# A DRAM-to-DRAM cache copy moved to another stage and cut into 16 transfers, in a hybrid decoder layer

**Profiler page.** How to read it: one execution, slowest core, us unless ns; L and a number is a source line. 1 busy time by engine, 2 the same in 40 slices (tenths; PEclk the granted TensorE clock), 3 DMA queues, 4 the chain that set the end, 5 groups by cost and what they waited for, 6 DMA issues and landing times.

```text
span 2027.7 us, 36353 instructions
## 1 busy us (share of the span) xinstructions
PE 1978.6 (98%) x13585; PEld 1935.2 (95%) x13585; DVE 1101.8 (54%) x1963; ACT 841.0 (41%) x1346; POOL 120.8 (6%) x186
## 2 busy tenths in 40 slices
PE   7999999988999999999989999999999999999997
PEld 6999999988999999999989999999999999999996
DVE  5322563323666765654357666534666644566655
ACT  6332564334344443543354444323444433344443
POOL 2710101110000000110000000000000000000001
PEclk8999999999999999999999999999999999999997
DMA  7997646776554654776754555555555555555452
GB/s 229 236 272 187 161 110 167 192 222 168 133 151 129 166 145 129 203 192 170 190 132 118 152 145 145 151 153 152 145 145 151 152 153 145 146 151 153 125 157 82
DMA packets 545996, 324.71 MB, mean 160 GB/s; under 512 B 12753, under 2 KB 535426, under 8 KB 545272
## 3 DMA queue, kind: packets, MB, share of 16 engines
q1 hardware_dynamic: 520976, 272.14, 50.3%
q0 software_dynamic: 11200, 41.29, 7.0%
q10 hardware_dynamic: 13736, 10.14, 1.7%
HBM read 305.01 MB, written 22.04 MB: 161 GB/s over the span
## 4 chain that ended last, share of the span: by engine, by line
PE 91%; DVE 3%; DMA 2%; ACT 2%; issue 1%; SPq 0%; ACTq 0%; POOL 0%; DVEq 0%; POOLq 0%
PE ps L1641 82%; PE ps L1632 7%; DMA raw<-in_w_in 1%; DVE wlo L1106 1%; PE ps L2193 1%; DMA xtok<-in_x_prompt 1%; PE ps L1854 0%; ACT hH L1002 0%; ACT hf L675 0%; DVE xsq L1494 0%; PE ps L1800 0%; DVE x L1523 0%; ACT whi L632 0%; DMA sg<-merge_gates 0%; DVE hf L1136 0%
## 5 line engine op out<-in xcount | busy, mean ns | idle before, releaser
L1641 PE MATMUL ps<-hH,whi 128*128 128x320 f32 x2752 | 869.6, 316 | 14.1 <-DVE hL L1505 5.1
L1106 DVE TENSOR_TENSOR wlo<-raw,whi 128x1024 fp32r<-128x1024 f32 x504 | 595.1, 1222 | 509.3 <-ACT whi L632 490.9
L1641 PE MATMUL ps<-hH,wlo 128*128 128x320 f32 x2752 | 852.0, 310 | 0.0
L1641 PE MATMUL ps<-hL,whi 128*128 128x320 f32 x2752 | 851.7, 309 | 0.0
L1641 PEld LDWEIGHTS ps<-hH,whi 128*128 128x128 f32 x2752 | 518.7, 188 | 27.7 <-issue 13.0
L632 ACT ACTIVATE whi<-raw 128x1024 fp32r<-128x1024 f32 x253 | 268.0, 1059 | 621.6 <-PE ps L1641 601.3
L1641 PEld LDWEIGHTS ps<-hL,whi 128*128 128x128 f32 x2752 | 518.9, 189 | 1.0
L1641 PEld LDWEIGHTS ps<-hH,wlo 128*128 128x128 f32 x2752 | 518.2, 188 | 0.0
L634 ACT ACTIVATE whi<-raw 128x1024 fp32r<-128x1024 f32 x253 | 264.4, 1045 | 18.9 <-DMA raw<-in_w_in 18.7
L1641 PE MATMUL ps<-aH,whi 128*128 128x320 f32 x704 | 218.1, 310 | 1.1 <-DVE wlo L1106 1.1
L1641 PE MATMUL ps<-aH,wlo 128*128 128x320 f32 x704 | 217.5, 309 | 0.0
(11 more groups left out here) (301 smaller groups left out, 1793.9 us busy)
## 6 DMA issues: line engine op xcount, KB each, us to landing
raw<-in_w_up SPq DMA_DIRECT2D x176, 512.0 KB, 4.7
raw<-in_w_in SPq DMA_DIRECT2D x170, 512.0 KB, 5.0
raw<-in_w_down SPq DMA_DIRECT2D x80, 512.0 KB, 4.6
raw<-in_w_out SPq DMA_DIRECT2D x32, 512.0 KB, 4.6
w_buf<-in_cmp_w SPq DMA_DIRECT2D x32, 256.0 KB, 5.3
raw<-in_w_branch_a SPq DMA_DIRECT2D x16, 512.0 KB, 4.5
raw<-in_w_branch_b SPq DMA_DIRECT2D x16, 512.0 KB, 5.1
merge_gates<-mgate ACTq DMA_DIRECT2D x32, 160.0 KB, 2.1
```

The costliest lines, as they stand in the source:

```text
L1106: TT(wlo[:, slot, rows], raw[:, slot, rows], whi[:, slot, rows].bitcast(F32), ALU.subtract).then_inc(lo_ready, 1)
L1641: ins = pe.matmul(out, ww[:, slot, w, :], xx[:, k, :], start=(start and q == 0 and p_ == 0), stop=(stop and q == last and p_ == 2), skip_g ...
```

**Old kernel.**

- measured, median of 3: 2031.95 us (2031.69 to 2032.03)
- span of the profiled execution: 2027.7 us
- busy: TensorE, VectorE, ScalarE, GpSimd: 98%, 54%, 41%, 6%
- chain that ended last: TensorE, VectorE, DMA, ScalarE: 91%, 3%, 2%, 2%
- DMA in all: 324.71 MB, mean 160 GB/s
- load of a half tile in the feed-forward stage (`w_up`): 512 KB, 4.7 us from issue to landing, median of 176
- the copy of the window cache: 1 transfer, 3968 KB, 24.4 us from issue to landing, issued at 434.07 us

**Task.**

```python
def decoder_layer(x, past, q_pos0, lb, params):
    h = rmsnorm(x, ln1)
    (q_a, kvc, kvs, kvw, g_nsa, q_b, f_b, i_b, og_b, g_mrg) = jnp.split(h @ w_in, splits, axis=-1)
    ...
        win_src = jnp.concatenate([win_buf.astype(kvw.dtype), kvw], axis=1)
        new_win = win_src[:, t:]          # sample group: rows 8.. of the cache, then the 8 new rows
    o_a = nsa_mixer(...)                  # compressed, selected and window attention
    ...
    o_hg, s_fin = hgrn2_chunked(...)      # recurrent branch
    ...
    mixed = (jax.nn.sigmoid(ga) * (o_a @ w_a) + jax.nn.sigmoid(gb) * (o_hg @ w_b)) @ w_o
    x1 = x + rmsnorm(mixed, ln2)
    ffn, new_conv = conv_ffn(rmsnorm(x1, ln3), conv_buf, w_up, cw, cb, w_dn)
    y = x1 + rmsnorm(ffn, ln4)
    return y, (kvc, kvs, new_win, s_fin.astype(x.dtype), new_conv)
```

**Modification.** The one transfer on GpSimd's queue is taken out of its place. In the feed-forward stage, after the load of `hrow`, GpSimd issues 16 transfers of half a sequence each (124 rows of 2 KB), the i-th when TensorE has finished 4 + 8i tiles of that stage. The wait at the end of the program counts 16 transfers.

```diff
-            win = a["state_win_kv"][0].rearrange("b w c g d -> b (w c g d)")
-            po.dma_start(o[7][0].rearrange("b w c g d -> b (w c g d)")[:, 0:(PAST - DS) * 512],
-                         win[:, DS * 512:PAST * 512]).then_inc(copy_out, 16)
-
             po.wait_ge(ol_ok, HEADS + 4)
...
             po.dma_start(hrow[:], a["state_conv"][0].rearrange("b j (f p) -> f (b j) p", p=P)).then_inc(hrow_in, 16)
 
+            win_rows = (PAST - DS) // 2
+            for i in range(2 * DB):
+                b, w = i // 2, i % 2 * win_rows
+                po.wait_ge(used, N_FFN + 4 + 8 * i)
+                po.dma_start(o[7][0, b, w:w + win_rows].rearrange("w c g d -> w (c g d)"),
+                             a["state_win_kv"][0, b, DS + w:DS + w + win_rows].rearrange("w c g d -> w (c g d)")
+                             ).then_inc(copy_out, 16)
+
             po.wait_ge(nc_ok, 5)
...
-            po.wait_ge(copy_out, 16)
+            po.wait_ge(copy_out, 16 * 2 * DB)
```

**Forecast.** The prediction took TensorE to set the end (91% of the chain of waits, busy in 98% of the span). From 2031.95 us it took off 14.7 us, allowed 0 to 3 us for the sixteen transfers, and forecast 2017.5 us, range 2015 to 2021 us.

**After the run.** Change in run time: -0.65%.

The kernel takes 2018.24 us (median of 4, 2017.77 to 2019.40) where the one before takes 2031.82 us (median of 4, 2029.21 to 2032.03): 13.6 us less, a ratio of 0.9935 with a 95% interval of 0.9922 to 0.9947. The spans of the two profiled executions are 2016.9 and 2027.7 us.

A forecast was written before the change was run, and what follows sets the result against it.

The forecast's parts named there:

- The price of the old place: Around 444 to 464 us: without the copy, 13.1 us of TensorE idle and 1.6 us of slow-clock work go, 14.7 us.
- some of the gap would stay: At the old place: part of the early gap may remain, as the DMA engines are well used there without the copy.
- load and copy share the DMA engines: At 434 us: the weight load, elsewhere about 5 us, is on the chain for 26.51 us because it shares engines with the copy.
- The new place costs next to nothing: Feed-forward stage: each 248 KB transfer adds an estimated 1.5 us, a load goes from 4.7 to about 6.2 us, nothing waits.
- The ring: Feed-forward stage: a ring of two weight tiles, in which a load of about 6.2 us should make nothing wait.
- the 0 to 3 us that the prediction allowed: Feed-forward stage: allowance for the cost of all sixteen transfers together.
- The slower case: Feed-forward stage: each transfer on one DMA engine holds a load about 12 us, costs TensorE some 6 us, sixteen times: 2113 us; slower 0.02.
- the gain at the gap reaches the end whole: From the gap to the kernel's end: TensorE is the bound from there on, so the 14.7 us should reach the end.

**Why the prediction was right, and what it had off.**

**The main cause.** The kernel is faster because no weight load is held up by the copy any more. Before, one DRAM-to-DRAM copy of 3968 KB was issued at 434.07 us, 0.25 us behind the load of half a weight tile; that load landed after 26.5 us, and TensorE stood idle for 13.1 us. TensorE's waits from 425 to 500 us in the kernel before (what it waited for: us in total, times, longest; `KTs` is work that ScalarE does in order behind the split of that load):

```profile
PE ps L1632 <- ACT KTs L841: 13.1, 1, 13.1
```

Its granted clock fell to 0.50 (1.2 GHz) in that time, and it made its first matmuls behind the gap at that clock. After, the stretch has no idle time, and the matmuls behind it start 14.96 us earlier. With the copy left out altogether the kernel took 2015.3 us and had no gap there either, so that the copy, and nothing else at that place, is the cause.

**The price of the old place: right.** The prediction put it at 13.1 us of idle time and 1.6 us of slow matmuls, 14.7 us. The traces show just that: 14.96 us right behind the gap, of which 0.28 us lay ahead of it. It allowed that some of the gap would stay, as the DMA engines are well used there without the copy; none stayed: TensorE is busy for 20.00 of 20.00 us from 444 to 464 us, with the DMA engines at 0.50 and 0.46.

**How the load was held up: only in part said.** The prediction said that load and copy share the DMA engines. They do not share them evenly. The queues from 446 to 458 us in the kernel before, while the load waits (packets, MB, share of 16 engines):

```profile
q0 software_dynamic: 38, 2.03, 39.1%
...
q1 hardware_dynamic: 76, 0.04, 1.6%
```

The queue of the copy (q0) moves 2.03 MB in 38 packets, and the queue of the weight loads (q1) 0.04 MB in 76 packets. The copy's packets are 62 KB, so that 32 of the 38 make up the 2.03 MB, and 0.04 MB in 76 packets is about 0.5 KB each. The Trainium skill, "DMA: Bandwidth & Descriptors", section "Queues, rings and completion order", states that an engine takes turns between its queues and drains a whole packet of one before it goes to the next. The trace fits this: by count the load's queue gets its turns, two packets for each of the copy's, and by bytes next to nothing. With the copy cut into 16 at the old place the two queues moved 411 and 414 packets from 440 to 450 us, but 3.24 and 0.21 MB. So the load lands when the copy is over, at 460.3 us against 458.5 us. Packets of 4 KB do not free the load: with the copy in such packets the copy's queue moved 3.05 MB in 1119 packets from 450 to 462 us, the loads' queue 0.42 MB in 822, and a load still took 19.5 us. In every run with the whole copy in one go, the longest load was held for 15.5 us or more.

**The new place costs next to nothing: right, but a load did not even grow.** The prediction had a load grow from 4.7 to about 6.2 us and the ring of two tiles take that up. The loads did not grow at all (median 4.6 us, longest 5.9 us; before, 4.7 and 6.4). A transfer of 248 KB lands in 2.7 to 3.3 us. The ring has far more room than 1.5 us: with all 16 transfers in a row a load took 15.5 us and TensorE did not wait, and with the copy as one transfer a load took 21.0 us and TensorE waited 4.9 us. From the kernel without the copy to the changed one the feed-forward stage grows by 0.3 us (908.0 to 908.3 us). A cost that the prediction did not name lies at the end of the program, where GpSimd's last DRAIN takes 4.49 us after the change and 3.18 us before. Both together are within the 0 to 3 us that the prediction allowed.

**The slower case did not occur.** It had each small transfer on one DMA engine, holding a load for about 12 us. The transfers landed in 3.3 us at most, and the totals have the copy in 256 packets of 15.5 KB, 16 for each transfer.

**The total: 2018.2 us against 2017.5 us forecast.** The step that was a little off is that the gain at the gap reaches the end whole. It is 14.7 us there, 14.3 us at the start of the feed-forward stage, and 13.6 us between the medians, but only 10.8 us between the spans of the two profiled executions. That the medians come so close to the forecast is in part luck: timed executions of the kernel before lie between 2028.45 and 2033.55 us, and the profiled one, by its span, is near their low end. Between the two profiled executions the rest goes in the feed-forward stage and in the last microseconds. From the transposes of `hrow`, at the start of the feed-forward stage, to the last convolution rows, near its end, it takes 906.2 us before and 908.3 after. The copy has no part in that: without it the same stretch takes 908.0 us, with the copy cut into 16 at the old place 908.5 us, with the copy in small pieces at the old place 906.2 us. What differs is the granted clock. Windows of 10 us from 46 to 56 us behind the transposes, in the kernel before, the changed one, the one without the copy and the one with small pieces, in this order (us, PE, PEld, DVE, ACT, POOL busy, clock, DMA share, GB/s):

```profile
1090.40:1100.40 10.00, 7.76 (x54) 7.50 (x53) 8.85 (x20) 6.06 (x9) 0.00 (x0) 1.00 0.40 112
```

```profile
1075.80:1085.80 10.00, 7.77 (x43) 7.50 (x42) 8.85 (x20) 6.71 (x9) 0.51 (x1) 0.83 0.45 130
```

```profile
1075.40:1085.40 10.00, 7.76 (x43) 7.50 (x42) 8.85 (x20) 6.35 (x9) 0.00 (x0) 0.83 0.40 113
```

```profile
1078.60:1088.60 10.00, 7.75 (x54) 7.49 (x53) 8.86 (x20) 6.06 (x9) 0.00 (x0) 1.00 0.41 120
```

TensorE is idle for the same 2.2 us in all four, waiting for VectorE's split (2.2 us at the longest). The clock granted over the window is full in two and 0.83 in the other two, which get 43 matmuls done in the place of 54; eleven matmuls at full clock are 11 x 0.147 = 1.6 us (7.08 us for 48), most of the 2.1 us. Why the clock falls in one execution and not in another isn't shown.

From the last convolution rows to the end it takes 77.1 us before and 78.8 after. Of these 1.7 us 1.3 us are the longer DRAIN on GpSimd. It goes with the 16 transfers in the feed-forward stage: with all 16 issued in a row there it takes 4.49 us too, and in the six kernels without them it takes 3.17 to 3.26 us, also with the same 16 transfers at the old place. Why it is longer isn't shown.

**What moved and what cut.** The prediction did not ask which part of the change earns the gain. One of them alone earns some 8 us: the kernel took 2022.8 us with the copy moved to the feed-forward stage but uncut, 2023.8 us with it cut into 16 at the old place, and 2022.9 us with it uncut at the old place in the program but issued 9 us later. These three are too close to rank. Moved and cut, the kernel took 2017.1 us without spacing the 16 transfers and 2018.2 us with it.

**What to carry to other kernels.**

A bulk copy that nobody waits for can still hold a load that everybody waits for. Look at the moment of its issue: find the load in the trace for which the engine that sets the time waits, take off that wait, and what is left is how long a load may be out at that moment (13 to 19 us here); a copy is free where it holds no load longer than that. Choosing a better moment and cutting the copy both help, and the two together were enough here, without spacing the parts.

**What the runs showed of the hardware that was not expected.**

A DRAM-to-DRAM copy of 3968 KB was done in 64 packets of 62 KB and took 21.8 to 24.4 us; the same bytes in 256 packets of 15.5 KB, from 16 transfers issued in a row, took 17 to 18 us; in 992 packets of about 4 KB, from two transfers, they took 27 us, from 441.8 us to the landing of the second half at 444.4 + 24.3 = 468.7 us.

The same 2.2 us of idle time of TensorE at the start of the feed-forward stage was followed by a granted clock of 1.00 over 10 us in two of the eight profiled executions and of 0.83 in the six others. The stage took 906.2 us in the first two and 908.0 to 908.5 us in five of the others (in the sixth TensorE also waited for the uncut copy there). That is as much as the medians of some of these runs differ.

The DRAIN with which GpSimd ends the program took 4.49 us in the two kernels that issue 16 DRAM-to-DRAM transfers in the feed-forward stage and 3.17 to 3.26 us in the six others, one of which issues the same 16 transfers at 434 to 441 us. Why it is longer isn't shown.
